# A two-layer encoder trunk on eight cores: new load, evacuation and product orders in its attention and conv stages

## What was changed

- Queue of transfers: the `v`, `o` and `up0` halves move ahead of units; by the end of the attention fewer units have been loaded, and up to seven of them move to the time of `dn0` and `p1`.
- VectorE's sums of the units move with them: those up to unit 22, instead of up to unit 26, stand ahead of `o_norm(0)`.
- Attention: the second half of the queries goes to PSUM bank 7; `logits(0)` comes ahead of the values; logits, `turn_p` and the evacuations of `v` each come one step earlier; `turn_p(7)` stands ahead of `attend`.
- Front: fewer `keep_clock`; ScalarE makes the high part of the first weight half as two pieces, then `tile_high(0)`, then the other two pieces.
- Conv: `sum_taps(0)` moves from behind `p1` chunk 2 into chunk 3; the products of tile 7 (the eighth) are made by VectorE ahead of tile 6; `keep_clock` of 4 and 3 becomes 2 and 2.

```diff
@@ -242,6 +242,7 @@
         U_AT, RES_AT, TR_AT, PT_AT, MOD_AT = (0, 1), (2, 3), (4, 5), 6, 7
+        Q_AT = (TR_AT[0], MOD_AT)
@@ -257,7 +258,7 @@
         halo_mm, down_mm, fourth_out = (sem(n) for n in ("halo_mm", "down_mm", "fourth_out"))
-        pool_prod = sem("pool_prod")
+        pool_prod, last_prod = sem("pool_prod"), sem("last_prod")
         gain_ready, rinv_ready, xn_ready, xn_second = (sem(n) for n in ("gain_ready", "rinv_ready", "xn_ready", "xn_second"))
@@ -398,59 +399,52 @@
             load_half("q", 0, 1)
+            load_after("v", 0, 0, ("k", 0, 0))
+            load_half("q", 1, 0)
             load_units(8)
-            load_half("q", 1, 0)
-            load_units(9)
-            load_after("v", 0, 0, ("k", 0, 0))
             load_half("q", 1, 1)
-            load_units(10)
             load_after("v", 0, 1, ("k", 0, 1))
-            load_units(11, 12, 13)
+            load_units(9, 10, 11, 12)
             load_after("v", 1, 0, ("k", 1, 0))
-            load_units(14, 15)
+            load_units(13)
+            load_after("o", 0, 0, ("q", 0, 0))
+            load_units(14)
+            load_after("o", 1, 0, ("q", 0, 1))
+            load_units(15)
             load_after("v", 1, 1, ("k", 1, 1))
             load_units(16)
-            load_after("o", 0, 0, ("q", 0, 0))
+            load_after("o", 0, 1, ("q", 1, 0))
             load_units(17)
-            load_after("o", 1, 0, ("q", 0, 1))
-            load_units(18)
+            load_after("o", 1, 1, ("q", 1, 1))
             load_after("up0", 0, 0, ("v", 0, 0))
-            load_units(19)
-            load_after("o", 0, 1, ("q", 1, 0))
+            load_units(18, 19)
+            load_after("up0", 0, 1, ("v", 0, 1))
             load_units(20)
-            load_after("o", 1, 1, ("q", 1, 1))
-            load_units(21)
-            load_after("up0", 0, 1, ("v", 0, 1))
-            load_units(22, 23)
             load_after("up0", 2, 0, ("v", 1, 0))
-            load_units(24)
+            load_units(21, 22)
             sp.wait_ge(logit_mm, 2 * HEADS)
             load_half("up0", 1, 0)
+            load_units(23)
+            load_half("up0", 1, 1)
+            load_units(24)
+            load_after("up0", 2, 1, ("v", 1, 1))
             load_units(25)
-            load_half("up0", 1, 1)
-            load_units(26, 27)
-            load_after("up0", 2, 1, ("v", 1, 1))
-            load_units(28)
             load_after("up0", 3, 0, ("v", 1, 1))
-            load_units(29)
+            load_units(26)
             load_half("up0", 3, 1)
-            load_units(30)
-            load_units(31)
             load_half("up0", 4, 0)
+            load_units(27)
             load_half("up0", 4, 1)
-            load_units(32)
             for n in (5, 6):
...
                     load_half("up0", n, half)
-                load_units(n + 28)
+                load_units(n + 23)
             load_after("up0", 7, 0, ("o", 0, 0))
             load_after("up0", 7, 1, ("o", 1, 0))
-            load_units(35)
             load_after("up0", 8, 0, ("o", 0, 1))
             load_after("up0", 8, 1, ("o", 1, 1))
-            load_units(36)
             for n in range(ATT_CHUNKS + SLOTS, len(CHUNKS)):
@@ -459,10 +453,10 @@
                     load_half(*CHUNKS[n], half)
-                if n <= ATT_CHUNKS + SLOTS + 6:
-                    load_units(37 + n - ATT_CHUNKS - SLOTS)
-                if CHUNKS[n][0] == "up1" and CHUNKS[n][1] < 3:
-                    load_units(44 + CHUNKS[n][1])
+                if n <= ATT_CHUNKS + SLOTS + 13:
+                    load_units(30 + n - ATT_CHUNKS - SLOTS)
+                if CHUNKS[n][0] == "up1" and CHUNKS[n][1] < 4 and CHUNKS[n][1]:
+                    load_units(43 + CHUNKS[n][1])
                 if CHUNKS[n] == ("up1", UPS - 1):
@@ -492,7 +486,7 @@
                 gate_diag(g, 1)
-            for n, m in enumerate(POOL_TILES):
+            for n, m in enumerate(POOL_TILES[:-1]):
                 pool.wait_ge(glu_done, m + 1)
@@ -518,18 +512,19 @@
+            def hi_pieces(h, pieces):
+
+                act.wait_ge(*half_ready(h))
+                for piece in pieces:
+                    cols = piece_of(piece)
+                    A.activation(hi_of(h)[:, cols], raw_half(h)[:, cols], ACT.Copy).then_inc(hi_done, 1)
+
             def hi(h):
...
                     act.wait_ge(half_used, SPLIT[NUMBER[h] - HI_BUFS] + 1)
-                if h == 0:
-                    for piece in range(4):
-                        cols = piece_of(piece)
-                        A.activation(hi_of(h)[:, cols], raw_half(h)[:, cols], ACT.Copy).then_inc(hi_done, 1)
-                else:
-
-                    A.activation(hi_of(h)[:], raw_half(h), ACT.Copy).then_inc(hi_done, 4 if h < 4 else 1)
+                A.activation(hi_of(h)[:], raw_half(h), ACT.Copy).then_inc(hi_done, 4 if h < 4 else 1)
@@ -557,7 +552,7 @@
             A.activation(rstd[:], rstd[:], ACT.Exp, scale=-0.5).then_inc(rstd_ready, 1)
-            hi(HALF["k", 0, 0])
+            hi_pieces(HALF["k", 0, 0], (0, 1))
@@ -590,7 +585,9 @@
-            tile_of(0)
+            tile_high(0)
+            hi_pieces(HALF["k", 0, 0], (2, 3))
+            tile_local(0)
             act.wait_ge(rel_mm, 1)
@@ -632,7 +629,7 @@
                 act.wait_ge(half_used, END_OF["q", c])
-                A.activation(xn[0:LOCAL, S * c:S * (c + 1)], psum[0:LOCAL, TR_AT[c]], ACT.Copy, scale=HD ** -0.5)\
+                A.activation(xn[0:LOCAL, S * c:S * (c + 1)], psum[0:LOCAL, Q_AT[c]], ACT.Copy, scale=HD ** -0.5)\
                  .then_inc(q_evac, 1)
@@ -684,35 +681,37 @@
             q_of(0)
+            hi(HALF["v", 0, 1])
             q_evacuate(1)
-            hi(HALF["v", 0, 1])
             exp_of(0)
...
             pt_evacuate(1)
+            exp_of(3)
             hi(HALF["v", 1, 0])
             pt_evacuate(2)
-            exp_of(3)
+            exp_of(4)
+            pt_evacuate(3)
             v_evacuate(0)
...
             v_evacuate(3)
-            exp_of(4)
-            pt_evacuate(3)
+            exp_of(5)
             hi(HALF["v", 1, 1])
-            exp_of(5)
             pt_evacuate(4)
...
             exp_of(6)
+            pt_evacuate(5)
             gate_evacuate(0, 1)
-            pt_evacuate(5)
             exp_of(7)
             pt_evacuate(6)
+            v_evacuate(4)
+            v_evacuate(5)
             pt_evacuate(7)
-            for n in range(4, 8):
-                v_evacuate(n)
+            v_evacuate(6)
+            v_evacuate(7)
@@ -900,10 +899,9 @@
                 M(psum[:, half], ones[0:1], c_sb[:, S * half:S * (half + 1)], start=True, stop=True).then_inc(c_mm, 1)
-            keep_clock(3, 2)
+            keep_clock(1, 2)
             for m in range(4):
                 tile_squares(m)
-            keep_clock(1, 2)
             for m in range(4, DK):
@@ -912,7 +910,7 @@
               start=True, stop=True).then_inc(rel_mm, 1)
-            keep_clock(3, 2)
+            keep_clock(2, 2)
@@ -954,11 +952,11 @@
             def queries(c, beside=()):
-                pe.wait_ge(k_evac, c + 1)
-                h_half("q", c, 0, TR_AT[c], LOCAL, READY[0])
+                pe.wait_ge(k_evac, K_ORDER.index(Q_AT[c]) + 1)
+                h_half("q", c, 0, Q_AT[c], LOCAL, READY[0])
                 for step, n in beside:
                     step(n)
-                h_half("q", c, 1, TR_AT[c], LOCAL, READY[0])
+                h_half("q", c, 1, Q_AT[c], LOCAL, READY[0])
@@ -975,7 +973,7 @@
                 if m == 0:
-                    pe.wait_ge(q_evac, 2)
+                    pe.wait_ge(q_evac, 1)
                 for mp in range(2):
@@ -1025,12 +1023,12 @@
             queries(1, [(turn_q, 0)])
-            v_half(0, 0, [[(logits, 0), (turn_q, 1)], [(logits, 1)], [(turn_p, 0)], [(logits, 2)]])
-            v_half(0, 1, [[(turn_p, 1)], [(logits, 3)], [(turn_p, 2)], [(logits, 4)]])
-            v_half(1, 0, [[(turn_p, 3)], [(logits, 5)], [(gate_0, 0), (turn_p, 4)], [(logits, 6)]])
-            v_half(1, 1, [[(turn_p, 5), (gate_0, 1)], [(logits, 7)], [(turn_p, 6)],
-                          [(attend, 0), (attend, 1), (attend, 2), (attend, 3)]])
-            turn_p(7)
+            logits(0)
+            v_half(0, 0, [[(turn_q, 1), (logits, 1)], [(turn_p, 0)], [(logits, 2)], [(turn_p, 1)]])
+            v_half(0, 1, [[(logits, 3)], [(turn_p, 2)], [(logits, 4)], [(turn_p, 3)]])
+            v_half(1, 0, [[(logits, 5)], [(gate_0, 0), (turn_p, 4)], [(logits, 6)], [(turn_p, 5)]])
+            v_half(1, 1, [[(gate_0, 1), (logits, 7)], [(turn_p, 6)], [(turn_p, 7), (attend, 0), (attend, 1)],
+                          [(attend, 2), (attend, 3)]])
@@ -1103,6 +1101,8 @@
                         turn(c - 1)
+                    if c in beside and kind == "p1":
+                        sum_taps(beside[c])
                     for k in range(DK):
@@ -1119,9 +1119,7 @@
                         h_half(kind, c, 1, U_AT[c % 2], t, ready if c == 0 else None)
```

(84 more changed lines are left out.)

## The program it belongs to

```python
D_MODEL, SEQ, DEPTH, FFN_DIM, CONV_WIDTH = 1024, 512, 2, 2816, 31

def conv_ffn(h, w_up, w_dw, b_dw, w_down):
    a = causal_dwconv(h @ w_up, w_dw) + b_dw          # 3 taps
    g, val = jnp.split(a, 2, axis=-1)
    return (jax.nn.silu(g) * val) @ w_down

def conformer_conv(h, w_pw1, b_pw1, w_dw, b_dw, ln_g, ln_b, w_pw2, b_pw2):
    a = h @ w_pw1 + b_pw1
    a = a[..., :D_MODEL] * jax.nn.sigmoid(a[..., D_MODEL:])
    a = causal_dwconv(a, w_dw) + b_dw                 # 31 taps
    a = jax.nn.silu(layernorm(a, ln_g, ln_b))
    return a @ w_pw2 + b_pw2

def reference(x, c, ...):
    c_act = jax.nn.silu(c)
    for layer in range(DEPTH):                        # 0: differential attention, 1: conformer_conv
        mod = c_act @ ada_w[layer] + ada_b[layer]     # (D,) x (D, 6 D)
        sh1, sc1, g1, sh2, sc2, g2 = jnp.split(mod, 6, axis=-1)
        h = rmsnorm(x, norm_g[layer, 0]) * (1.0 + sc1) + sh1
        y = (diff_attention, conformer_conv)[layer](h, ...)
        x = x + g1 * y
        h = rmsnorm(x, norm_g[layer, 1]) * (1.0 + sc2) + sh2
        x = x + g2 * conv_ffn(h, ff_w_up[layer], ff_w_dw[layer], ff_b_dw[layer], ff_w_down[layer])
    return rmsnorm(x, final_g)
```

## Baseline

| | |
|---|---|
| median of 3 runs | 499.74 us |
| the profiled execution's own time | 502.23 us |
| its span (slowest core, core 2) | 500.4 us; cores 490.9 to 500.4 |
| mean granted TensorE clock | 0.919 on core 2, 0.922 on core 3, 0.960 to 0.974 on the others |
| busy of 500.4 us | TensorE 464.4, VectorE 276.3, ScalarE 156.5, GpSimd 33.7 |
| moved by DMA | 153.67 MB; in forty slices of the span the DMA engines are over 90% busy in nearly all up to slice 37, half busy in slice 38, and idle behind it |
| of it `w_halves` and `ada_w` | 94 and 48 transfers of 1 MB, median 20.7 and 15.7 us from issue to landing |
| granted clock on core 2 by stretch | 1.00 to 80 us, 0.81 in most of 100 to 240 us, 0.65 in 170 to 190 us, 1.00 in 250 to 390 us |

### Its profile

How to read it: one execution, slowest core, us unless ns; L and a number is a source line. 1 busy time by engine, 2 the same in 40 slices (tenths; PEclk the granted TensorE clock), 3 DMA queues, 4 the chain that set the end, 5 groups by cost and what they waited for, 6 DMA issues and landing times. The chain is left out here.

```text
span 500.4 us, 7870 instructions; the slowest of 8 cores (490.9 to 500.4 us)
## 1 busy us (share of the span) xinstructions
PE 464.4 (93%) x3225; PEld 267.6 (53%) x3225; DVE 276.3 (55%) x589; ACT 156.5 (31%) x367; POOL 33.7 (7%) x21
## 2 busy tenths in 40 slices
PE   9999998799999479899999999999989989999993
PEld 3388864476768423333344445557764367777430
DVE  1499925887987355434656763228773416533503
ACT  5344332343522300323243340051215143333411
POOL 0000000000110000000000001005570000000100
PEclk9999999788888758788899999999999989999998
DMA  8999999999899997999999999999999999999500
GB/s 251 320 330 311 286 322 331 346 337 322 259 334 340 338 346 268 301 354 315 346 333 344 342 329 344 327 330 338 337 344 323 341 337 333 337 338 335 193 0 21
DMA packets 22809, 153.67 MB, mean 307 GB/s; under 512 B 2677, under 2 KB 3885, under 8 KB 4342
## 3 DMA queue, kind: packets, MB, share of 16 engines
q1 hardware_dynamic: 20896, 151.27, 90.0%
q10 hardware_dynamic: 1878, 1.91, 1.7%
HBM read 152.89 MB, written 0.27 MB: 306 GB/s over the span
## 5 line engine op out<-in xcount | busy, mean ns | idle before, releaser
L1265 DVE CUSTOM_DVE_ANT_0 ada_buf<-ada_buf,cact,prm 128x1024 f32<-128x1024 f32 x96 | 119.2, 1279 | 28.0 <-DMA ada_buf<-ada_w 28.0
L950 PE MATMUL psum<-raw,h_f 128*98 128x512 f32 x208 | 100.0, 636 | 0.4 <-ACT h_f L622 0.3
L1470 DVE SCALAR_TENSOR_TENSOR taps<-psum,prm,taps 128x96 f32<-128x96 f32 (+1 forms) x176 | 38.7, 292 | 65.1 <-ACT taps L780 65.1
L950 PEld LDWEIGHTS psum<-raw,h_f 128*98 128x98 f32 x208 | 35.6, 176 | 54.2 <-issue 53.5
L1110 PE MATMUL psum<-raw,h_f 128*64 128x256 f32 x480 | 56.0, 386 | 0.0
L1110 PEld LDWEIGHTS psum<-raw,h_f 128*64 128x64 f32 x480 | 33.5, 138 | 18.4 <-issue 3.5
L780 ACT ACTIVATE taps<-psum,prm 128x96 f32<-128x96 f32 (+1 forms) x88 | 29.6, 416 | 31.2 <-PE psum L1083 15.8
L488 POOL TENSOR_TENSOR diag<-ident,mod 128x512 f32<-128x512 f32 x8 | 11.0, 1378 | 396.3 <-PE psum L885 156.5
L1101 PE MATMUL psum<-raw,h_f 128*32 128x128 f32 x960 | 30.2, 279 | 0.4 <-ACT h_f L622 0.4
L869 PE MATMUL psum<-w_hi,hk_hi 128*128 128x512 f32 x64 | 30.4, 475 | 0.0
L1101 PEld LDWEIGHTS psum<-raw,h_f 128*32 128x32 f32 x960 | 25.7, 111 | 6.3 <-issue 5.9
(11 more groups left out here) (149 smaller groups left out, 564.6 us busy)
## 6 DMA issues: line engine op xcount, KB each, us to landing
raw<-w_halves SPq DMA_DIRECT2D x94, 1024.0 KB, 20.7
ada_buf<-ada_w SPq DMA_DIRECT2D x48, 1024.0 KB, 15.7
xt<-x_win SPq DMA_DIRECT2D x2, 1024.0 KB, 7.5
bias<-rel_scratch ACTq DMA_DIRECT2D x2, 294.0 KB
x<-x_loc ACTq DMA_DIRECT2D x1, 392.0 KB
prm<-params ACTq DMA_DIRECT2D x1, 320.5 KB, 10.0
out<-xn SPq DMA_DIRECT2D x2, 128.0 KB, 2.3
maskt<-key_mask ACTq DMA_DIRECT2D x1, 196.0 KB
```

The lines of the kernel that those rows point to most:

```text
L950: last = M(psum[0:t, bank], h_f[:, k, 0:t], raw_half(h)[:, cols], start=(k == 0), stop=(k == DK - 1))
L1265: op = V.tensor_tensor_reduce(place[:, j], place[:, j], cact[:], 1.0, col("ada_b", mod_at(layer, part, m)), ALU.mult, ALU.add, mod_col(lay ...
L1470: op = V.scalar_tensor_tensor(out=tap, in0=psum[:, TR_AT[c % 2], t_in * j + back:t_in * j + back + t], scalar=col("ff", w), in1=tap, op0=A ...
```

## Expected

It took TensorE on the slowest core, core 2, as the bound, with nearly no gap after the attention. Sum: 499.7 - 7 - 2 - 1.5 - 1 = about 488 us, range 481 to 495.

## Timing with the edit

The edit cost 3.7% of the run time.

The changed kernel takes 517.38 us (median of 4 runs, 516.63 to 517.97), the kernel before in the same session 499.14 us: 1.0368 times as long, 95% interval 1.0338 to 1.0397. It is 18 us slower where 12 us faster was forecast.

What follows compares the result with a forecast made beforehand.

Steps and rivals of the forecast that it cites:

- The wait for the attention's output: Attention's end: TensorE's wait for the first normalized output nearly goes, 7 us on core 2, up to 14 on core 7.
- The wait of 2.7 us for the output of v: Attention: v's output is evacuated earlier, taking perhaps 1 to 2 of the 2.7 us TensorE waits; 1.5 in the sum.
- This can be kept to the end: After the attention: core 2's TensorE has nearly no gap; transfers end some 25 us ahead of the last product.
- The strongest way to slower: Transfers late for conv and second up projection, or turn_p(7) stalls TensorE; clock falls for long: 503 us; slower 0.04.
- The weight of the down projection: First down projection: core 7 waits 3.2 us for a weight, now with seven units fewer ahead, some 21 us of transfers.
- The conv's end: End of conv: even, last sum within 1 us of 375.8; shorter clock keeping gives back 1 us.
- The clock: Output projection on core 2: without a long pause its first half avoids the lower clock, about 2 us won.

Runs made afterwards that it cites:

- the best version with it: Changed kernel with unit sums 38 to 43 moved later, mostly behind the norm, and first up projection's sums one chunk later: 497.92 and 499.97 us, 1.0112 of the kernel before.

## Afterwards

### Why the prediction was wrong

The change made the kernel slower because VectorE had to wait for transfers that nobody needed yet, in front of work that TensorE was waiting for. The change loads up to seven units of the modulation weights later, in the time of the first down projection and the conv. VectorE's program kept the sums of four of them (units 38 to 41) ahead of the residual behind the first down projection. They arrive 9.3 to 9.7 us apart, and TensorE stood for 28.8 us in one piece. When these sums were moved behind the norm, with the transfers left as changed, the wait was 1.18 us, and cores at full clock spanned 478.1 to 483.9 us against 509.9 to 515.1 us of the changed kernel (the latter in another session, in which the kernel before took 499.1 us, against 492.1 to 497.6 us here).

Point by point:

- *The wait for the attention's output would nearly go (7 us on one core, up to 14 on another).* Right, and more: TensorE reaches the first up projection 15.2 us earlier on core 0, and 21.8 us earlier on core 2 (181.6 against 203.4 us), where the rest of the attention also ran at clock 1.00 instead of 0.81 or lower. What was not forecast is that a wait of TensorE for VectorE's softmax step, ahead of the second group of logits, grew from 2.3 to 7.0 us on core 0.
- *The wait of 2.7 us for the output of v would lose 1 to 2 us.* Right: 1.2 us are left.
- *This can be kept to the end.* This is the step that failed. It looked at TensorE (hardly a gap from there on), at the weights (seven units fewer ahead of the last one of the down projection, some 21 us) and at the end of the transfers. It did not follow the seven units themselves. The four units 38 to 41 now come behind seven more chunks of weights, 14 transfers: the sums of unit 38 began at 307.2 instead of 264.1 us on core 0, 43 us later. The program of VectorE in the diff still had `summed(38)` to `summed(41)` ahead of `residual(1)`. The kernel before had two sums there, of units 42 and 43, each behind a wait of 7 us for its transfer; they were done 3.25 us before the residual could start, so there was no room for more.
- *The strongest way to slower: transfers late for the conv and the second up projection, or a stall of TensorE at `turn_p(7)`, 503 us.* Transfers were late, but for VectorE and one stage sooner, and the price was 517 us. No wait for a weight above 0.9 us and none at `turn_p(7)` is in the changed kernel's waits.
- *The lead in the up projection.* It was taken for granted too. One unit's sum stands in each chunk, and a unit comes every 9 us while a chunk's products take 7.03 us; TensorE waited 9.9 us and its lead on core 0 fell from 15.2 to 1.9 us. With the four sums behind the norm and each sum of the up projection one chunk later, these waits went down to 0.8 to 4.0 us, and the kernel was 4 to 6 us faster than with the sums behind the norm alone, at a like clock.
- *The weight of the down projection would come in time.* Right: the 3.2 us of waiting are gone, and they did not come back when the long wait was removed.
- *The conv's end is even.* Right as a cost, though the sum of the forecast took 1 us off for it. With the conv part alone the kernel took 0.9983 of the time before (0.9943 to 1.0024). In the changed kernel the stage took 57.2 instead of 55.0 us on core 0, at a mean clock of 0.90 behind the long wait, and 55.7 us on core 7 at 0.97; with no long pause ahead it took 55.4 us on a core at full clock.
- *The clock.* Forecast were 2 us won at the first half of the output projection on core 2. They came, and more: the first half took 7.08 instead of 10.88 us, the second 7.08 instead of 8.63. A fall of the clock elsewhere stood only in the way to slower, behind a stall, and had no place in the sum. With the long wait removed, cores that fell to 0.81 took about 20 us more than those that did not (499.5 and 501.2 against 478.1 to 483.9 us in one execution), and with all eight fallen the kernel took 504 us. So the attention's win has not been had as a faster kernel in any run: the best version with it took 1.0112 times as long as the kernel before. Why a pair of cores falls in one execution and not in another stays open, and so does whether the removed pauses have to do with it: with a pause of 19 to 22 us put back into the attention, half of the cores fell all the same.

### What to carry to other kernels

Transfers in one queue that runs at its full rate are a fixed sum: each one moved back must be followed to its reader, and from there to all that stands behind the reader in that engine's program. When loads are reordered, move the waits for them in the consumer's program with them, to just ahead of the first real use, and check where the arrival interval (here 9.3 us) is longer than the compute interval (here 7 us). A wait labelled with one engine may be a chain: ScalarE, VectorE, transfer.

### What the runs showed of the hardware

TensorE's clock has in these traces a level between 1.2 and 2.4 GHz: granted 0.81 of full speed. On core 4 of the kernel with the four sums behind the norm it is 1.00 from 180 to 260 us, with TensorE busy most of the time, then 0.81 in each stretch of 10 us from 290 to 440 us, and 1.00 again from 450 us on, with TensorE as busy as before. The cost can be read there: in the same 160 us, core 4 at 0.81 got through 1700 products and core 3 at 0.99 through 2028. In the kernel before, core 2 is at 0.81 or lower from about 87 to 245 us. Cores of a pair (0 and 1, 2 and 3, and so on) went together, and in the same execution others with the same program stayed at 1.00. In a repeated run of the changed kernel, core 0 went to 0.81 at about 285 us, stood for 20.5 us and was at 0.81 again until about 440 us. Late in the long pause itself, from 320 to 340 us in the profile of the changed kernel, the granted clock is 0.50, which is 1.2 GHz, and TensorE's first products behind it still run at it.

The Trainium skill, page "TensorE: Matmul & The Clock Gate", Part 1, tells of a peak-current limiter at 13/16 of the clock, 1.95 GHz, which takes the whole die once three of its cores run dense matmuls and holds while the load lasts. The traces agree with the level (0.81). They differ in the rest: cores 4 and 5 fell while 6 and 7 of the same die stayed near 1.00, and the clock came back at about 445 us under the same load. In the kernel before, six of eight busy cores had a mean of 0.960 to 0.974.
